# A decoder step on one core: weight products in plain float32 instead of three float32r parts

## The edit

A plain float32 matmul on the unsplit operands takes the place of the three float32r ones, and the splits of weights, activations and attention output go. The feed-forward runs in one pass over 22 feature tiles, and the down projection takes its 22 tiles in three parts. All weights, those of the modulation products from the seventh on included, come in chunks of 1 MB (8 tiles x 256 columns) through one ring of six buffers (four in the attention stages). These modulation products are of 256 columns and stand inside units instead of at the norm boundaries. Loops are unrolled. ScalarE takes over the first tap of the feed-forward's convolution and writes the modulated activations straight to the matmul's operand.

```diff
-            def unit(phase, i, s, hi, lo, slot=None, waits=(), between=None):
...
-                for k in range(kk):
...
-                    for w, hs in ((w_hi[s], (hi, lo)), (w_lo[s], (hi,))):
-                        for h in hs:
-                            for c in range(2):
-                                last = mm(pu[slot][:, PSO + HALF * c:PSO + HALF * (c + 1)], w[:, k, :],
-                                          h[:, k, HALF * c:HALF * (c + 1)],
-                                          start=(k == 0 and w is w_hi[s] and h is hi),
-                                          stop=(k == kk - 1 and w is w_lo[s]))
-                last.then_inc(S["unit_done"], 1)
+            def tile(s, w, k, src, start, stop):
+
+                for c in range(2):
+                    last = mm(pu[s][:, PSO + HALF * c:PSO + HALF * (c + 1)], w, src[:, k, HALF * c:HALF * (c + 1)],
+                              start=start, stop=stop)
+                return last
+
+            def unit(phase, u, key, half, norm=None):
+
+                n = UBASE[phase] + u
+                q = MOD_AT.get((phase, u))
+                if q is not None:
+                    mod_product(q)
+                bank_free(n)
+                w = landed(key)
...
+                for k in range(KT):
...
+                    last = tile(n % 2, w[:, k, 128 * half:128 * half + 128], k, act if phase == "mix_out" else h, k == 0, k == KT - 1)
+                    if k == KT - 1:
+                        last.then_inc(S["unit_done"], 1)
+                if q is not None:
+                    mod_transpose(q)
...
+            def down(l):
+
+                for c in range(4):
...
+                    for j, (k0, k1) in enumerate(DOWN_PARTS):
+                        w = landed((f"down{l}", c, j))
+                        for s in range(2):
+                            if j == 0:
+                                bank_free(n + s)
+                            for k in range(k0, k1):
+                                if c == 0 and s == 0:
+                                    pe.wait_ge(S["act_ready"], FT * l + k + 1)
+                                last = tile(s, w[:, k - k0, 128 * s:128 * s + 128], k, act, k == 0, k == FT - 1)
...
-            mod_boundary(6, 1)
+            norm_sum(1)
+            norm_tiles(2, range(KT))
...
-            def split_hi(phase, i, s, first=False):
-
-                w_wait(act, phase, i, s)
-                if not first:
-                    act.wait_ge(S["unit_done"], UBASE[phase] + 2 * i + s - 1)
-                k = KOF[phase]
-                fn(w_hi[s][:, 0:k, :], w_raw[s][:, 0:k, :], ACT.Copy).then_inc(S["w_hi_ready"], 1)
...
-            def split_lo(n, s, k):
-
-                dve.wait_ge(S["w_hi_ready"], n + 1)
-                v.tensor_tensor(w_lo[s][:, 0:k, :], w_raw[s][:, 0:k, :], w_hi[s][:, 0:k, :].bitcast(f32), ALU.subtract)\
-                    .then_inc(S["w_lo_ready"], 1)
```

More of the change, by code:

```diff
@@ L38 @@
     _n += _c
+DOWN_PARTS = [(0, 8), (8, 16), (16, 22)]
 KV_SLOTS = [0, 1, 3, 5, 2, 4]
[L43 to L48, removed]
+MODS = [(0, c) for c in range(6)] + [(k, c) for k, n in ((1, 12), (4, 8), (2, 12), (3, 12)) for c in range(n)]
@@ new lines, with stream, mod @@
+FIRST_MODS = ("z2", "z0", "z1", "w0", "z0", "z1")
+MOD_AT = {("mix_in", u): 6 + (u - 6) // 2 for u in range(6, 24, 2)}
+MOD_AT |= {("mix_out", u): 15 + u // 2 for u in range(0, 8, 2)}
+MOD_AT |= {("up0", u): 19 + (u + 1) // 2 for u in (*range(0, 44, 2), 43)}
+MOD_AT |= {("down0", u): 42 + u // 2 for u in range(0, 8, 2)}
+MOD_AT |= {("up1", u): 46 + u // 2 for u in range(0, 8, 2)}
+RING, RING_W = 6, 4
+def stream():
+    order = []
+    def mod(phase, unit):
+        if (phase, unit) in MOD_AT:
+            order.append(("mod", MOD_AT[phase, unit], 0))
+    for c in range(4):
+        mod("mix_in", 6 * c)
+        order += [("mix_in", c, 0), ("mix_in", c, 1)]
+        mod("mix_in", 6 * c + 2)
+        order.append(("mix_in", c, 2))
+        mod("mix_in", 6 * c + 4)
+    for c in range(4):
+        mod("mix_out", 2 * c)
+        order.append(("mix_out", c, 0))
+    for l in range(2):
+        for c in range(11):
+            mod(f"up{l}", 4 * c)
+            order += [(f"up{l}", c, 0), (f"up{l}", c, 1)]
+            mod(f"up{l}", 4 * c + 2)
+            mod(f"up{l}", 4 * c + 3)
+        for c in range(4):
+            mod(f"down{l}", 2 * c)
+            order += [(f"down{l}", c, j) for j in range(3)]
+        if l == 0:
+            order += [("kv", c, 0) for c in range(6)] + [("q", c, 0) for c in range(4)]
+            order += [("attn_out", c, 0) for c in range(4)]
+    return order
@@ new lines, with freed_at, place_stream @@
+STREAM = stream()
+LANDING = {"q": 64, "attn_out": 64}
+SLOT, LANDED, BEFORE, FREED = {}, {}, {}, {}
+def freed_at(key):
+    phase, c, j = key
+    if phase == "mod":
+        return "mod_done", c + 1
+    if phase[:4] == "down" and j < 2:
+        return "part_done", 8 * int(phase[4]) + 2 * c + j + 1
+    last = 6 * c + 3 + j if phase == "mix_in" else 4 * c + 2 + j if phase[:2] == "up" else 2 * c + 1
+    return "unit_done", UBASE[phase] + last + 1
+def place_stream():
+    last, landed = [None] * RING, [0] * RING
+    last[0] = last[1] = ("mod", 3, 0)
+    FREED["mod", 3, 0] = freed_at(("mod", 3, 0))
+    nxt = 2
+    for key in STREAM:
+        size = RING_W if key[0] in ("kv", "q", "attn_out") else RING
+        s = nxt % RING
+        while s >= size:
+            nxt += 1
+            s = nxt % RING
+        nxt += 1
+        BEFORE[key], last[s] = last[s], key
+        landed[s] += LANDING.get(key[0], 16)
+        SLOT[key], LANDED[key] = s, landed[s]
+        FREED[key] = freed_at(key)
@@ L125, in decoder_step @@
         o, o_at = place("o", (128, KT, NT))
[L126 to L131, removed]
+        h, h_at = place("h", (128, KT, NT))
+        e_at = place("spare", (128, KT, NT))[1]
+        w_at = place("weights", (128, RING_W, KT, 256))[1]
+        ring = [place(f"ring{s}", (128, KT, 256), f32, w_at + 8192 * s)[0] for s in range(RING_W)]
+        ring += [place(f"ring{s}", (128, KT, 256), f32, e_at + 8192 * (s - RING_W))[0] for s in range(RING_W, RING)]
         PT = keep("PT", 128, PT_TILES * 128)
-        modT = keep("modT", 128, 4 * len(MODS), NC9)
+        modT = keep("modT", 128, 112, NC9)
         ident = keep("ident", 128, 128)
@@ L187, in decoder_step @@
         mw = {}
-        for where, start, count in (("z", z_at, 3), ("h", h_at, 2), ("w", w_at, 2)):
+        for where, start, count in (("z", z_at, 3), ("w", w_at, 1)):
             put = layer(start)
@@ L240, in decoder_step @@
         RT = put("RT", 128, 2, 2592)
-        mrow = [put(f"mrow{s}", 128, 512) for s in range(2)]
+        wg = put("wg", 128, KT, 48)
         pgb = [put(f"pgc{s}", 128, 2, 256) for s in range(4, 8)]
@@ L300, in mod_places, with mod_tile @@
         def mod_places(q):
[L301 to L309, removed]
+            if q < 4:
+                return pu[q % 2][:, 0:512], nt[q % 2][:, 0:512], pu[q % 2][:, 512:512 + 4 * NC9]
+            if q < 6:
+                return pm[q % 2], nt[q % 2][:, 0:512], pnb[q % 2][:, 0:4 * NC9]
+            return pm[0][:, 0:256], nt[q % 2][:, 0:256], pm[1][:, 0:2 * NC9]
+        def mod_tile(q):
+            k, c = MODS[q]
+            return 24 * k + (4 if q < 6 else 2) * c
         sbank = [[pu[0][:, 0:512], pu[0][:, 512:1024]], pnb]
@@ L328, in site @@
             return modT[:, b0:b0 + 8, :], modT[:, b0 + 8:b0 + 16, :], modT[:, b0 + 16:b0 + 24, :] if k < 4 else None
[L331 to L342, removed]
         class Chain:
             def __init__(self, e, s):
-                self.e, self.s, self.n, self.off = e, s, 0, 0
+                self.e, self.s, self.n = e, s, 0
             def mark(self, ins):
@@ L405, in decoder_step, with chunk_free @@
         block = ctx.enter_context(nc.Block())
[L407 to L419, removed]
+        def chunk_free(e, key):
+            if key is not None:
+                e.wait_ge(S[FREED[key][0]], FREED[key][1])
         valid = [128, 88, 88, 128, 128, 8] + [128] * 12 + [72, 64]
@@ L469, in _ @@
-            for q in range(3):
-                mod_weights(q)
-            def weights(phase, i, s, src, first=False):
-                if not first:
-                    hold(sp, S["w_lo_ready"], UBASE[phase] + 2 * i + s - 1)
-                k = KOF[phase]
[L477 to L507, removed]
@@ L523, in _, with first_mod, weights @@
[L523 to L526 removed]
+            def first_mod(q):
+                where = FIRST_MODS[q]
+                if q >= 4:
+                    sp.wait_ge(S["mod_done"], q - 2)
+                sp.dma_start(mw[where][:, :, :], w_mod[0][:, :, 512 * q:512 * q + 512]).then_inc(S[f"mod_in_{where}"], 16)
+            def weights(key):
+                phase, c, j = key
+                s = SLOT[key]
+                chunk_free(sp, BEFORE[key])
+                if phase == "q":
+                    for f in range(2):
```

(247 more changed lines are left out.)

587 lines of the change are left out of this document (125 added, 462 removed).

## The program it belongs to

```python
def modulated_norm(x, c, w_mod, b_mod, g):
    shift, scale, gate = jnp.split(c @ w_mod + b_mod, 3, axis=-1)
    h = rmsnorm(x, g) * (1 + scale[:, None, :]) + shift[:, None, :]
    return h, gate[:, None, :]

def short_conv_mixer(h, prev, w_in, conv_w, conv_b, w_out):
    bg, cg, u = jnp.split(h @ w_in, 3, axis=-1)
    y, st = causal_conv(cg * u, prev, conv_w, conv_b)
    return (bg * y) @ w_out, st

def conv_ffn(h, prev, w_up, conv_w, conv_b, w_down):
    up, st = causal_conv(h @ w_up, prev, conv_w, conv_b)
    u, g = jnp.split(up, 2, axis=-1)
    return (jax.nn.silu(g) * u) @ w_down, st

for l in range(DEPTH):
    h, gate = modulated_norm(x, c, mod_w[l, 0], mod_b[l, 0], norm_g[l, 0])
    # l == 0: short_conv_mixer; l == 1: sparse attention on shared K/V rows (w_kv, w_qg, w_out)
    x = x + gate * rmsnorm(o, norm_g[l, 1])
    h, gate = modulated_norm(x, c, mod_w[l, 1], mod_b[l, 1], norm_g[l, 2])
    o, st = conv_ffn(h, ffn_prev[l], ffn_w_up[l], ffn_conv_w[l], ffn_conv_b[l], ffn_w_down[l])
    x = x + gate * rmsnorm(o, norm_g[l, 3])
```

## The kernel as it stood

| | before |
|---|---|
| time, median of 3 (lowest to highest) | 1620.69 us (1618.06 to 1623.13) |
| profiled execution's span | 1618.2 us |
| PE (TensorE) busy | 1511.9 us, 93% |
| PEld (weight loads) busy | 1368.6 us, 85% |
| DVE (VectorE) busy | 789.6 us, 49% |
| ACT (ScalarE) busy | 609.6 us, 38% |
| POOL (GpSimd) busy | 330.3 us, 20% |
| DMA | 193.81 MB in 270472 packets, mean 120 GB/s |

### Its profile

The page is one execution under the profiler, slowest core; times in us unless marked ns, Lnnn a source line. Parts: engine busy times, 40 slices in busy tenths (PEclk is TensorE's granted clock), DMA queues, the critical chain, the costliest instruction groups (busy, mean ns, idle before and its releaser), DMA issues.

```text
span 1618.2 us, 32501 instructions
## 1 busy us (share of the span) xinstructions
PE 1511.9 (93%) x12225; PEld 1368.6 (85%) x12225; DVE 789.6 (49%) x1459; ACT 609.6 (38%) x1067; POOL 330.3 (20%) x336
## 2 busy tenths in 40 slices
PE   4899998899999999999988999997989999999996
PEld 3799996799999999889757755565949999999995
DVE  2534435666515664362132277656275663266634
ACT  3423333533323333252242266643353342233422
POOL 0011122011101112300003389951211110011120
PEclk9899999899999999999998899999989999999998
DMA  8523337333332333623963214643562333233321
GB/s 291 175 79 91 91 117 263 115 91 91 104 91 79 91 96 108 227 74 102 225 188 66 93 28 131 194 120 89 183 233 78 88 101 92 83 91 90 110 72 59
DMA packets 270472, 193.81 MB, mean 120 GB/s; under 512 B 32771, under 2 KB 236851, under 8 KB 270245
## 3 DMA queue, kind: packets, MB, share of 16 engines
q1 hardware_dynamic: 267761, 184.38, 38.1%
q10 hardware_dynamic: 2628, 8.33, 1.5%
HBM read 186.80 MB, written 10.45 MB: 122 GB/s over the span
## 4 chain that ended last, share of the span: by engine, by line
PE 77%; POOL 8%; DVE 8%; ACT 3%; SPq 2%; issue 1%; DMA 1%; DVEq 0%; ACTq 0%
PE pu L783 67%; POOL Pb L2120 8%; PE pu L719 2%; DVE x L1678 1%; PE pn L703 1%; PE pu L731 1%; PE pn L901 1%; DVE nt L1677 1%; PE pm L719 1%; DVE rstd L1645 1%; DVE nt L1658 1%; DMA xs<-in_x_prompt 1%; DVE Ss L1868 0%; DVE h_lo L1668 0%; PE pn L950 0%
## 5 line engine op out<-in xcount | busy, mean ns | idle before, releaser
L783 PE MATMUL pu<-h_hi,w_hi 128*128 128x260 f32 x2240 | 457.9, 286 | 21.0 <-DVE h_lo L1668 17.1
L783 PE MATMUL pu<-h_hi,w_lo 128*128 128x260 f32 x2240 | 454.5, 285 | 0.0
L783 PE MATMUL pu<-h_lo,w_hi 128*128 128x260 f32 x2240 | 454.4, 285 | 0.0
L783 PEld LDWEIGHTS pu<-h_hi,w_hi 128*128 128x128 f32 x2240 | 349.2, 191 | 28.1 <-issue 19.7
L783 PEld LDWEIGHTS pu<-h_hi,w_lo 128*128 128x128 f32 x2240 | 348.9, 190 | 0.0
L783 PEld LDWEIGHTS pu<-h_lo,w_hi 128*128 128x128 f32 x2240 | 348.6, 190 | 0.0
L1694 DVE TENSOR_TENSOR w_lo<-w_raw,w_hi 128x1024 fp32r<-128x1024 f32 (+1 forms) x164 | 215.7, 1316 | 245.3 <-ACT w_hi L1144 210.4
L1144 ACT ACTIVATE w_hi<-w_raw 128x1024 fp32r<-128x1024 f32 (+1 forms) x158 | 175.9, 1117 | 62.2 <-PE pu L783 62.2
L783 PE MATMUL pu<-act_hi,w_hi 128*128 128x260 f32 x832 | 167.8, 283 | 0.1
L783 PE MATMUL pu<-act_hi,w_lo 128*128 128x260 f32 x832 | 167.5, 283 | 0.0
L783 PE MATMUL pu<-act_lo,w_hi 128*128 128x260 f32 x832 | 167.3, 282 | 0.0
(11 more groups left out here) (313 smaller groups left out, 1634.4 us busy)
## 6 DMA issues: line engine op xcount, KB each, us to landing
w_raw<-in_ffn_w_up SPq DMA_DIRECT2D x88, 512.0 KB, 3.8
mw_z<-in_mod_w SPq DMA_DIRECT2D x14, 2048.0 KB, 13.0
w_raw<-in_ffn_w_down SPq DMA_DIRECT2D x32, 704.0 KB, 4.4
w_raw<-in_a_w_in SPq DMA_DIRECT2D x24, 512.0 KB, 3.7
mw_w<-in_mod_w SPq DMA_DIRECT2D x6, 2048.0 KB, 12.5
mw_h<-in_mod_w SPq DMA_DIRECT2D x4, 2048.0 KB, 11.0
w_raw<-in_w_kv SPq DMA_DIRECT2D x12, 512.0 KB, 3.6
w_raw<-in_a_w_out SPq DMA_DIRECT2D x8, 512.0 KB, 3.5
```

Of the source, the lines that this page charges most:

```text
L783: last = mm(pu[slot][:, PSO + HALF * c:PSO + HALF * (c + 1)], w[:, k, :], h[:, k, HALF * c:HALF * (c + 1)], start=(k == 0 and w is w_hi[s] ...
```

## On the chip

Slower: a run takes 16.0% more time than it did.

The changed kernel takes 1880.28 us (1875.41 to 1882.91, four runs) against 1619.38 us (1617.69 to 1623.13, four runs) for the kernel before: a ratio of 1.160, with a 95% interval of 1.157 to 1.163. It is slower by 261 us.

A forecast was written before the change was run, and what follows sets the result against it. The prediction took TensorE to bound the kernel, by its weight products. Its terms summed as 1621 + 255 - 20 - 15 + 33 = 1874 us; it gave 1872 us, range 1825 to 1910 us.

The forecast's parts named there:

- TensorE bounds the kernel, so one product's cost on TensorE decides: Weight products hold 67% of the chain of waits; each goes from 0.361 us to 0.448 us on TensorE.
- The size of that term: All 3072 weight products: +267 us at 0.448 us for 0.361 us, taken as +255 us for overhead in the short run.
- Splits and norm boundaries: Removed splits of weights and activations give -20 us; three norm boundaries without modulation products lose some 5 us each, -15 us.
- Modulation products in the units: Twelve modulation products of 512 columns, about 2.8 us each, come back inside units: +33 us, before partly beside VectorE.
- the forecast's three small terms: Removed splits -20 us, norm boundaries -15 us, modulation products inside units +33 us.
- The strongest way to end not slower: Plain matmul takes about 0.36 us in a long stream; kernel about 1615 us. Chances: faster 0.02, within 0.3% 0.01.

## Afterwards

### Why the prediction was right, and where its terms were off

The forecast was 1872 us (1825 to 1910) and slower; 1880.28 us was measured.

**TensorE bounds the kernel, so one product's cost on TensorE decides.** Right, and this is the main cause of the measured outcome. A weight product is one 128x128 weight tile times 260 columns. As a plain float32 matmul it takes 0.438 us in an unbroken stream (944 products in 413.89 us); the three float32r matmuls that it replaces take 0.361 us (528 products in 190.47 us). Over 3072 products that is 239 us of the 261 us lost. The plain matmul put alone into the kernel before made it 241.9 us slower; three float32r matmuls put back alone into the changed kernel took it to 1646.2 us, 234 us less. Fewer instructions do not mean less time: a third as many matmuls, each 3.65 times as long. At the level of 2.4 GHz (granted clock 1.00) 260 clocks are 0.108 us. Of that the float32r matmul takes 1.1 times and the plain one 4.05 times. The Trainium skill's page "FP8 and Floating Point Precision", section "TensorE Precision Notes", says that true float32 takes four passes through the array, high and low part of each operand with each other. The trace agrees, with 4.05, if a pass takes one clock a column, as the float32r matmul's 1.1 suggests. The split by hand leaves out the low x low product and so needs three.

**The size of that term.** The forecast took +255 us, between the +267 us that a short run of twelve plain matmuls gave (the sums of squares of a norm, 0.448 us a matmul) and a guess at the overhead in it. Measured: 234 to 242 us. The short run was too dear by 0.010 us a matmul, and over 3072 products such a hundredth is 30 us. The excess lies in one place: in the trace the second of its 24 records starts 0.324 us after the first (695.24 and 695.57 us), and each of the others 0.219 us after the one before it, which is 0.438 us a matmul, the measured price. So the row held the right number; dividing its whole length by the count blurred it.

**Splits and norm boundaries, -20 and -15 us.** The forecast wanted 35 us back from the two. The profiled spans differ by 259 us; without 239 us for the product and 41 us for the modulation products (below), some 20 us of gain are left. VectorE's work fell by 321 us, and little of it was on the path. Where the splits had held TensorE up, the kernel gained 4.2 us before the first weight product, and 2.0, 2.6 and 2.0 us in the boundaries, from the end of the last reciprocal to the next weight product. Outside the weight products and the boundaries the stages gained 30 us together: those 4 at the start, 19 in the compressed blocks, 6 in attention, 1 at the end. Of these, 16 us are modulation products that left (two pairs, 11 us, from the compressed blocks and one pair, 5.5 us, from attention). No run parts the rest.

The boundaries themselves are the step that was wrong. They gained only 3.1 us: -3.4, +3.9 and -3.6. Of each gain 2 us are the splits', so the modulation products that left had cost the first and the third some 1.5 us each: the rest of their time had passed beside VectorE, whose two reciprocals of 3.4 us and eight updates of x stand there in both kernels. The second boundary grew, and the trace shows two reasons. The first is the order of TensorE's work, which the change altered and the forecast did not look at. Among the sums of squares of x stand small matmuls for a bias of the compressed blocks (L851 before, L840 after), whose result no norm waits for. Before, 20 of their 56 records stood there and 36 came behind, from 704.36 us on, while the reciprocal ended and VectorE and ScalarE made the next operand; now all 56 stand there. In the chain of waits, before and after:

```profile
692.98 2.33 PE pm L851 x20
695.31 5.47 PE pn L703 x24
...
701.60 3.40 DVE rstd L1645
```

```profile
865.28 7.29 PE pm L840 x56
872.57 6.07 PE pn L685 x16
...
879.46 3.41 DVE rstd L1537
```

At 0.13 us each the 36 are about 4.7 us in front of the reciprocal. The second reason is the clock. The sixteen records of sums behind them (L685) took 0.379 us each where the kernel before took 0.23 us (5.53 us for 24), together 2.4 us more. TensorE is busy for 22.1 of 36.0 us in this boundary, before for 29.2 of 32.1 us, and the granted clock was 0.75 where it was 0.96. In the other two it was 0.82 and 0.81 for 0.94 and 0.93. No run changed the order or the clock alone, so both shares are read from the trace and not shown by an experiment.

**Modulation products in the units, +33 us.** The mechanism was right, the size too low. All but the first six are in units now, as 44 products of 256 columns. Left out on TensorE alone they gave back 71.6 us (1808.65 us), 1.63 us for each of 44. The forecast counted the twelve of 512 columns that had stood at boundaries; they are 24 of the 44, so 39 us. The ten others had stood bare on TensorE before too: 31 us of the chain of waits (14 in the feed-forwards, 11 in the compressed blocks, 6 in attention) against 20 x 1.63 = 33 us now. That makes +41 us.

**Together.** The two runs that changed the product alone leave 19 us (261 less 242) and 30 us (1646.2 us beside 1615.8 us) for all else, as the 41 us less some 20 us do (21 us), where the forecast's three small terms summed to -2 us: they were 21 to 32 us too low. The product's term was 13 to 21 us too high. That these errors nearly cancelled is luck, and it is why the time was only 8 us off.

**The strongest way to end not slower** was that a plain matmul in a long stream would take 0.36 us. It takes 0.438 us, in both kernels, with real weights and with a fixed tile (1882.53 us). (By the forecast's own terms that way would have ended at 1619 us, not 1615.)

### What to carry to other kernels

Where TensorE is full, price the form of the matmul first, by the interval in a long unbroken run and not by the count of instructions: three float32r matmuls were cheaper than one plain float32 matmul, and with VectorE and ScalarE relieved of 503 us, the rest of the kernel gained only some 20 us. Work that is moved out of a place where TensorE waits for another engine and into a stage where it is full is paid in full (1.63 us for each modulation product). In a boundary, look at what stands before the last matmul that the next reciprocal needs: in this kernel 18 small matmuls (36 records) moved in front of it, and the boundary grew. A short run of the wanted instruction elsewhere in the trace is a good ruler, if the interval is taken from start to start behind its first record.

### What the runs showed of the hardware

A plain float32 matmul appears as two records of matmul and two of weight load. The records start 0.219 us apart, and the matmul takes 0.438 us for 260 columns; a float32r one is one record and takes 0.120 us. A norm boundary without modulation products on TensorE had a granted clock of 0.75 to 0.82 in the changed kernel, and 0.73 to 0.81 in the runs with three float32r matmuls and with the modulation products left out. With them it was 0.93 to 0.96 in the kernel before, and 0.86 to 0.94 there with the plain matmul. In the second boundary sixteen records of the sums of squares took 0.379 us each at a granted clock of 0.61, for 0.23 us at 1.00 before. The Trainium skill's page "TensorE: Matmul & The Clock Gate", section "HAM oscillation — how this bites in real kernels", says that idle stretches between bursts of matmuls put the array back to its lower clock; the boundaries of this case agree. With one float32r matmul for a product the loads of the first feed-forward kept the DMA engines 98% busy at 314 GB/s; the changed kernel asked them for 118 GB/s at 37% there.
